# LayerNorm sums of a convolution branch: halves of each chunk added on VectorE before the matmuls

**Profile.** How to read it: one execution, slowest core, us unless ns; L and a number is a source line. 1 busy time by engine, 2 the same in 40 slices (tenths; PEclk the granted TensorE clock), 3 DMA queues, 4 the chain that set the end, 5 groups by cost and what they waited for, 6 DMA issues and landing times.

```text
span 652.6 us, 11399 instructions; the slowest of 8 cores (650.4 to 652.6 us)
## 1 busy us (share of the span) xinstructions
PE 623.9 (96%) x3719; PEld 289.4 (44%) x3719; DVE 328.4 (50%) x526; ACT 311.2 (48%) x538; POOL 109.2 (17%) x159
## 2 busy tenths in 40 slices
PE   6889999989999999989999999999999999999995
PEld 5434334344445545434444444444444444444442
DVE  6758675655244667564335333344444434444445
ACT  4697778664236568796774222212222221222234
POOL 7010000060002032140002111212121121212210
PEclk9999999999999999999999999999999999999999
DMA  8979607571654844069954901110040000511114
GB/s 226 318 221 133 220 1 112 83 114 34 155 118 100 178 106 108 17 115 160 171 96 70 124 2 26 73 65 33 34 134 39 21 33 33 162 65 65 49 49 161
DMA packets 22647, 65.63 MB, mean 101 GB/s; under 512 B 2624, under 2 KB 11072, under 8 KB 19648
## 3 DMA queue, kind: packets, MB, share of 16 engines
q0 software_dynamic: 8928, 27.27, 23.3%
q1 hardware_dynamic: 13520, 37.39, 20.1%
q10 hardware_dynamic: 144, 0.26, 0.1%
HBM read 71.07 MB, written 10.62 MB: 125 GB/s over the span
## 4 chain that ended last, share of the span: by engine, by line
PE 77%; ACT 8%; issue 4%; DMA 4%; DVE 4%; SPq 1%; POOL 0%; ACTq 0%; DVEq 0%; POOLq 0%
PE psum L349 46%; PE psum L620 13%; PE psum L642 8%; ACT arena L778 7%; DVE arena L1081 3%; DMA arena<-win 3%; DMA arena<-arena 1%; PE psum L555 1%; ACT L778 1%; PE psum L466 1%; PE psum L459 1%; PE psum L590 1%; PE psum L492 1%; PE psum L411 1%; PE psum L599 1%
## 5 line engine op out<-in xcount | busy, mean ns | idle before, releaser
L349 PE MATMUL psum<-arena 128*128 128x512 bf16 x1664 | 382.7, 379 | 2.4 <-ACT arena L778 2.2
L349 PEld LDWEIGHTS psum<-arena 128*128 128x128 bf16 x1664 | 159.8, 98 | 201.2 <-issue 14.7
L778 ACT ACTIVATE arena<-psum 128x512 bf16<-128x512 f32 (+1 forms) x260 | 144.7, 588 | 180.6 <-PE psum L349 166.8
L778 ACT ACTIVATE arena<-arena 128x512 f32<-128x512 f32 (+4 forms) x208 | 125.4, 625 | 128.9 <-DVE arena L1081 96.0
L1081 DVE TENSOR_TENSOR arena<-psum,arena 128x512 f32<-128x512 f32 (+3 forms) x143 | 105.2, 739 | 150.1 <-PE psum L620 59.3
L1081 DVE TENSOR_TENSOR arena<-arena 128x512 f32<-128x512 f32 (+3 forms) x119 | 78.3, 660 | 68.3 <-ACT arena L778 53.7
L620 PE MATMUL psum<-arena 128*128 128x512 bf16 x384 | 98.5, 379 | 0.0
L1489 POOL TENSOR_TENSOR arena<-arena 128x512 f32<-128x512 f32 (+4 forms) x66 | 59.5, 905 | 136.1 <-DVE arena L1089 132.2
L1089 DVE SCALAR_TENSOR_TENSOR arena<-psum,arena 128x512 f32<-128x512 f32 (+2 forms) x52 | 37.0, 712 | 51.5 <-PE psum L620 43.3
L620 PEld LDWEIGHTS psum<-arena 128*128 128x128 bf16 x384 | 37.6, 98 | 45.3
L642 PE MATMUL psum<-arena 128*128 128x512 bf16 x256 | 57.4, 379 | 0.0
(11 more groups left out here) (73 smaller groups left out, 232.9 us busy)
## 6 DMA issues: line engine op xcount, KB each, us to landing
arena<-win POOLq DMA_DIRECT2D x11, 1024.0 KB, 16.3
arena<-taps SPq DMA_DIRECT2D x32, 271.8 KB, 5.2
arena<-xtok SPq DMA_DIRECT2D x16, 512.0 KB, 5.8
arena<-xm SPq DMA_DIRECT2D x15, 512.0 KB, 14.8
out<-arena POOLq DMA_DIRECT2D x12, 512.0 KB, 3.0
arena<-win SPq DMA_DIRECT2D x8, 512.0 KB, 15.7
arena<-wo POOLq DMA_DIRECT2D x3, 1024.0 KB, 25.9
taps<-arena SPq DMA_DIRECT2D x16, 136.0 KB, 3.3
```

The lines of the kernel that those rows point to most:

```text
L349: ins = e.matmul(bank(b), lhsT=w[:, c, kc, :], rhs=src[:, kc, :], start=kc == 0, stop=kc == KC - 1)
L778: return e.activation(out=out, in_=in_, func=func, **kw)
```

**Old kernel.**

- median of 3 runs: 657.64 us (655.97 to 748.72)
- the profiled execution: time, span of its slowest core: 654.16 us, 652.6 us
- spans of the 8 cores: 650.4 to 652.6 us
- granted TensorE clock: 0.995 to 0.999 of full speed
- TensorE busy: 623.9 us (96%)
- VectorE busy: 328.4 us (50%)
- ScalarE busy: 311.2 us (48%)
- GpSimd busy: 109.2 us (17%)

**Reference program.**

```python
def layernorm(x, g, b):
    xf = x.astype(jnp.float32)
    mu = jnp.mean(xf, axis=-1, keepdims=True)
    var = jnp.mean(jnp.square(xf - mu), axis=-1, keepdims=True)
    y = (xf - mu) * lax.rsqrt(var + LN_EPS)
    return (y * g.astype(jnp.float32) + b.astype(jnp.float32)).astype(x.dtype)

def conformer_conv(u, b_glu, w_dw, b_dw, ln_g, ln_b):   # CONV_W = 512, CONV_K = 31
    u = u + b_glu
    a = u[..., :CONV_W] * jax.nn.sigmoid(u[..., CONV_W:])
    c = lax.conv_general_dilated(a, w_dw, window_strides=(1,), padding=[(CONV_K - 1, 0)],
                                 dimension_numbers=('NWC', 'WIO', 'NWC'),
                                 feature_group_count=CONV_W) + b_dw
    return jax.nn.silu(layernorm(c, ln_g, ln_b))

def reference(...):
    ...
        h = rmsnorm(x, norm_g[l])
        proj = h @ w_in[l]  # (B,S,IN_W)
        ...
        y_attn = (a * jax.nn.silu(g_attn)) @ w_o_attn[l]
        c = conformer_conv(u_conv, b_glu[l], w_dw[l], b_dw[l], ln_g[l], ln_b[l])
        y_conv = (c * jax.nn.silu(g_conv)) @ w_pw[l] + b_pw[l]
        ...
        y_cross = (m * jax.nn.silu(g_cross)) @ w_o_cross[l]
        gates = jax.nn.sigmoid(merge).reshape(B, S, N_BRANCH, D_MODEL)
        merged = gates[:, :, 0] * y_attn + gates[:, :, 1] * y_conv + gates[:, :, 2] * y_cross
        x = x + merged @ w_out[l]
    return rmsnorm(x, final_norm_g)
```

**Patch.** ScalarE's bf16 cast of each chunk is gone. VectorE adds the two f32 halves of the chunk to a bf16 tile of 256 columns (`halves_added`), ScalarE writes the squares in f32 instead of bf16, in two buffers, and VectorE adds the halves of those too (`squares_added`). The sums take one matmul for each chunk instead of two. Beside this, two pairs of weight loads share one semaphore each.

```diff
-    cbf = view(48128, [4, TG], BF)
-    csq = view(52224, [4, TG], BF)
+    c_halves = view(48128, [4, TU], BF)
+    sq_halves = view(50176, [4, TU], BF)
+    csq = [view(52224 + s * 2048, [TG], F32) for s in range(2)]
...
             def ln_stats(tg):
                 banks.open(e, ("mu", tg), 2, "lnmul", 4 * tg + 4)
                 for c in range(4):
-                    e.wait_ge(S("cbf"), 4 * tg + c + 1)
-                    for h in range(2):
-                        ins = e.matmul(bank(2, 0, TU), lhsT=onesm_ph, rhs=cbf[:, c, h * TU:(h + 1) * TU],
-                                       start=c + h == 0, stop=c + h == 4)
+                    e.wait_ge(S("sq_halves"), 4 * tg + c + 1)
+                    ins = e.matmul(bank(2, 0, TU), lhsT=onesm_ph, rhs=c_halves[:, c, :], start=c == 0, stop=c == 3)
                 ins.then_inc(S("bank2"), 1)
                 banks.open(e, ("ms", tg), 3, "var", tg + 1)
                 for c in range(4):
-                    for h in range(2):
-                        ins = e.matmul(bank(3, 0, TU), lhsT=onesm_ph, rhs=csq[:, c, h * TU:(h + 1) * TU],
-                                       start=c + h == 0, stop=c + h == 4)
+                    ins = e.matmul(bank(3, 0, TU), lhsT=onesm_ph, rhs=sq_halves[:, c, :], start=c == 0, stop=c == 3)
                 ins.then_inc(S("bank3"), 1)
...
             def conv_out(tg, c):
-                e.wait_ge(S("cfp"), 4 * tg + c + 1)
-                if tg > 0 and c == 0:
-                    e.wait_ge(*banks.full(("ms", tg - 1)))
-                act(csq[:, c, :], cfp[:, c, :], AF.Square)
-                act(cbf[:, c, :], cfp[:, c, :], AF.Identity).then_inc(S("cbf"), 1)
+                n = 4 * tg + c
+                e.wait_ge(S("cfp"), n + 1)
+                if n >= 2:
+                    e.wait_ge(S("sq_halves"), n - 1)
+                act(csq[c % 2], cfp[:, c, :], AF.Square).then_inc(S("csq"), 1)
...
+            def halves_added(tg, c):
+                if tg > 0 and c == 0:
+                    e.wait_ge(*banks.full(("ms", tg - 1)))
+                e.wait_ge(S("cfp"), 4 * tg + c + 1)
+                tt(c_halves[:, c, :], cfp[:, c, 0:TU], cfp[:, c, TU:], ALU.add)
+
+            def squares_added(tg, c):
+                e.wait_ge(S("csq"), 4 * tg + c + 1)
+                tt(sq_halves[:, c, :], csq[c % 2][:, 0:TU], csq[c % 2][:, TU:], ALU.add).then_inc(S("sq_halves"), 1)
...
                 for c in range(4):
                     conv_out(tg, c)
+                    halves_added(tg, c)
                     n = 4 * tg + c + 6
                     if n < 16:
                         glu(n // 4, n % 4)
                     elif n > 17:
                         qc_out(0, n - 18)
+                    squares_added(tg, c)
                     if tg > 0:
                         ln_gated(tg - 1, c)
                 ln_var(tg)
```

More of the change, by code:

```diff
@@ L523, in glu_halo @@
                 if c == 0:
-                    e.wait_ge(S("w_ug"), 16)
-                    e.wait_ge(S("w_ul"), 16)
+                    e.wait_ge(S("w_u"), 32)
                 b = banks.open(e, ("gh", c), c, "ahalo", c + 1)
@@ L627, in out_rows @@
                 if t == 0:
-                    e.wait_ge(S("wout0"), 16)
-                    e.wait_ge(S("wout1"), 16)
+                    e.wait_ge(S("wout"), 32)
                 for nh in range(2):
@@ L1550, in _ @@
             e.wait_ge(S("h"), 32)
-            load("w_ug", w_ug, win_d[3])
-            load("w_ul", w_ul, win_d[2])
+            load("w_u", w_ug, win_d[3])
+            load("w_u", w_ul, win_d[2])
             load("w_gc", w_gc, win_d[4])
@@ L1588, in _ @@
             for s in range(2):
-                load("wout%d" % s, wout[s], wout_d[:, :, s * 512:(s + 1) * 512])
+                load("wout", wout[s], wout_d[:, :, s * 512:(s + 1) * 512])
             for n in range(len(order)):
```

**Outcome.** About level: a run takes 0.26% more time than it did.

| | before | after |
|---|---|---|
| median, 20 runs each | 657.18 us | 658.13 us |
| ratio, 95% interval | 1 | 1.0026 (1.0015 to 1.0038) |
| spans of the 8 cores, profiled | 650.4 to 652.6 us | 653.9 to 655.5 us |
| TensorE busy | 623.9 us (96%) | 621.9 us (95%) |
| VectorE busy | 328.4 us (50%) | 341.2 us (52%) |

The kernel became slower by 0.26%, which is 1.7 us (1.0 to 2.5), well within 2%. In some executions, whatever the kernel, part of the cores run at a lower clock and the time is some per cent longer; every ratio here compares the other executions alone, which is why it is not the ratio of the two medians. The busy times are those of each kernel's slowest core in its profiled execution.

The account below looks back on a forecast made before the run. In the convolution's four token groups TensorE was taken as nearly always busy, VectorE deciding when late operands come. Terms: -1.3 (groups 0 and 1) + 1.3 (group 2) + 2 (group 3) = +2 us on 657.6, so 659.6 us, range 654.5 to 663.0.

Parts of the forecast that it names:

- Groups 0 and 1 give back 1.3 of 1.7 us: Convolution groups 0 and 1: slack between chunks lets removed sum matmuls return most of 1.7 us of TensorE, counted as 1.3.
- Group 2 loses 1.3 us: Convolution group 2: three and a half pairs of adds ahead of the sums cost about 2.2 us, less 0.9 saved: +1.3.
- Group 3 loses 2 us: Convolution group 3: late square and later adds delay the sums' last operand 2.5 to 3 us, less matmuls saved: +2.
- Later work is bound by TensorE and keeps it: After the convolution: TensorE sets the pace, so the net +2 us stays in the total time.
- An add costs 0.42 us, some 0.35 us of it not overlapped: VectorE, two 256-column adds per chunk: 0.42 us each, some 0.35 us not overlapped, 32 adds making 11 us.
- The way to the other side: All four groups: VectorE absorbs the adds in idle time, the whole 3.5 us of TensorE comes back, 654.1 us.

**Why the prediction was right.**

The forecast was 659.6 us, 2 us above the kernel before, made of less TensorE time in the early token groups and more waits for VectorE in the late ones. The measured change was +1.7 us (1.0 to 2.5) on 657.18 us.

**The main cause.** The change trades 32 sum matmuls of TensorE, 3.5 us, against 32 adds on VectorE, sixteen of which need a square that ScalarE makes in between. In token groups 2 and 3 VectorE was already late: its copy of a convolution chunk frees the bank that TensorE needs next, and its last add gives the sums their last operand. With the squares' add ahead of the next chunk's copy, VectorE idles for ScalarE (1.51 us in group 3) while a finished chunk lies in PSUM. On the slowest core TensorE's waits in the convolution rose from 1.3 to 6.3 us. With the old code put back in groups 2 and 3 alone, the kernel took 652.8 us, 0.43% under the kernel before; with only the squares' add moved behind the next chunk's copy and first add, the work unchanged, it took 655.1 us, 0.13% under it (0.29% under to 0.03% over), against 0.26% over for the change as it is. So 2.5 us, by the two intervals give or take 1.3 (an estimate), are due to where the squares' adds stand in VectorE's queue; the four convolution stretches, 2.6 us shorter in the mean of the eight cores, agree. In size that is the whole loss of 1.7 us and more, within wide limits.

**VectorE works its list in order.** In the Trainium skill, page "PSUM — Partial Sum Buffer", section "Engine vs sequencer instructions", the queues of ScalarE, VectorE and GpSimd are strictly first in, first out. The trace agrees: VectorE stood idle for 1.51 us before its add at 259.48 us, with convolution chunk 1 of group 3 ready for its copy since 255.

**Term by term.**

- *Groups 0 and 1 give back 1.3 of 1.7 us.* They gave all of it: 0.88 and 0.87 us. Projections of 3.6 us between the convolution chunks hide the adds, and the sums of group 1 had no wait for the last of them. The allowance of 0.4 us was needless.
- *Group 2 loses 1.3 us.* It lost 1.05 us. The mechanism, adds ahead of the sums' last operand less the matmuls saved, was right, and TensorE waited 2.18 us for that operand. The two sizes were off and cancelled in part: the seven adds were put at 2.2 us, though at the forecast's own 0.35 us each they make 2.45, and the last operand came 1.5 us later in the mean of the cores (22.37 us after the group's start against 20.84); of the 0.9 us saved only 0.5 lay behind that operand.
- *Group 3 loses 2 us.* It lost 3.2 us; this is the term that was mis-sized. The forecast had the squares' add wait for the square behind a swish, and that happened. It put the delay of the sums' last operand at 2.5 to 3 us; it was 3.6 us in the mean of the cores (21.24 us after the group's start against 17.67), and the matmuls saved behind it gave back 0.4 us. On the slowest core TensorE waited 1.56 us before the last convolution chunk and again 2.48 us for the sums.
- *Later work is bound by TensorE and keeps it.* Right for the merge, which takes 291.6 us in both. The stretch of cross-attention before it took 0.45 us more in the profiled executions. The sum of all stretches there, +3 us, is a mean over the cores, and the time is that of the slowest core. In timed runs listed core by core (22 of the kernel before, taken beside the experiments, and 14 of the changed kernel) the mean span rose by 2.9 us, from 652.1 to 654.9, and the slowest core's by 2.0, from 654.3 to 656.3. So that a net of +2 us, added up from stages, met the timed +1.7 so closely is partly luck: the stages themselves gave more.
- *An add costs 0.42 us, some 0.35 us of it not overlapped.* VectorE's busy time rose by 341.2 - 328.4 = 12.8 us, 0.40 us for each of the 32. The Trainium skill, page "VectorE: DVE Perf Modes", section "The TRN2 errata — SBUF-src ops pay a fixed extra latency per instruction", gives (N + 151)/0.96 ns for an f32 add of two tensors; the estimate for 256 columns is 424 ns, and the trace has 0.42 to 0.43 us.
- *The way to the other side, 3.5 us all won because VectorE absorbs the adds.* It did not come, and its size looks too large as well: with half of the sum matmuls left out and nothing added, the kernel won 2.2 us (1.2 to 3.2).

**What to carry to other kernels.**

Before moving work from a busy engine to an idler one, ask at each place in the program what that engine does next for the first: a share of 50% busy says nothing in a stage where its next copy frees a bank. An operation that needs a result of a third engine goes behind whatever others wait for, not in front; moving the squares' add so won 2.5 us here with the same instructions. A change can also be made only where there is slack: in two of four groups it made this kernel 2.8 us faster (1.8 to 3.9).

**What the runs showed of the hardware.**

TensorE's granted clock fell in short spells at the end of the convolution and at the start of cross-attention, in some profiled executions on few cores and in others on all. The granted clock is the number before the last two of each row below (after the busy times of PE, PEld, DVE, ACT and POOL come PEclk, the DMA share and GB/s). First the kernel with only the chunk's own halves added, core 3:
```profile
278.00:282.00 4.00, 1.92 (x7) 0.77 (x8) 1.33 (x2) 3.88 (x8) 3.59 (x6) 0.97 0.18 66
282.00:286.00 4.00, 4.00 (x13) 1.54 (x12) 2.64 (x4) 1.67 (x4) 2.42 (x5) 0.60 0.75 127
286.00:290.00 4.00, 3.15 (x13) 0.97 (x11) 1.81 (x4) 3.82 (x8) 0.75 (x2) 1.00 0.95 141
```
and the kernel before, core 1:
```profile
278.00:282.00 4.00, 2.37 (x10) 0.78 (x8) 2.65 (x5) 3.97 (x8) 2.46 (x4) 1.00 0.18 57
282.00:286.00 4.00, 3.58 (x16) 1.66 (x17) 2.15 (x4) 3.05 (x7) 1.56 (x4) 1.00 0.47 96
286.00:290.00 4.00, 3.02 (x12) 0.83 (x10) 2.99 (x5) 3.82 (x8) 2.73 (x6) 1.00 1.02 156
```
A mean of 0.60 over 4 us is most of it at the lower of the two levels, 1.2 GHz. Eight projection matmuls took 3.56 us there against 1.89 us at 2.4 GHz, 1.7 us more. Ahead of the spell TensorE had waited for ScalarE twice, 1.17 and then 1.85 us:
```profile
278.11 0.59 PE L597 MATMUL psum<-arena 128*128 128x512 bf16 x2 [1.17 <-ACT arena L775]
...
280.99 0.86 PE L588 MATMUL psum<-arena 128*128 128x512 bf16 x2 [1.85 <-ACT arena L775]
281.69 3.56 PE L349 MATMUL psum<-arena 128*128 128x512 bf16 x8
```
Between 264 and 300 us the clock was down to a mean of 0.95 on 2 cores of the kernel before, on all 8 of the changed kernel and of this one, on 7 of that with the later squares' add, on 6 of that with half the matmuls, and on 3 of that with the change in groups 0 and 1. The Trainium skill, page "TensorE: Matmul & The Clock Gate", section "What's actually happening", has a clock gate that goes by how busy TensorE has been; the rows agree that the spell follows a stretch in which it was half idle, but on core 1 of the kernel before a stretch much like it, 2.37 us busy of 4, was followed by none.

In the changed kernel such spells also followed the waits that the adds made: on four cores at 246 to 251 us, behind the sums of group 2, and on five at 267 to 274 us, behind those of group 3. The same place on core 1, with a spell,
```profile
246.32 0.27 PE L564 MATMUL psum<-arena 128*128 128x256 bf16 x1 [2.22 <-DVE arena L1076]
...
246.92 5.30 PE L350 MATMUL psum<-arena 128*128 128x512 bf16 x16
```
and on core 0, without one:
```profile
247.44 3.62 PE L350 MATMUL psum<-arena 128*128 128x512 bf16 x16
```
The spell behind the sums of group 2 cost nothing, as the waits ahead took it up: groups 2 and 3 together took 44.8 us on the two cores that had this spell alone there and on the three that had none, and core 1 does not wait before the last convolution chunk of group 3, where core 0 waits 1.57 us. On the three cores where a spell began before the sums of group 3 were done, the two groups took 45.2 to 45.3 us.

What a spell behind the convolution costs can be read from cores of one execution. The cross-attention stretch of the kernel before took 71.4 to 72.1 us on the six cores without a spell and 73.2 and 74.2 us on the two with one. With half of the sum matmuls left out it took 72.1 and 72.3 us on the two without and 73.8 to 74.1 us on the six with one; with the change in groups 0 and 1 alone, 71.7 to 72.2 us on five cores and 73.6 to 73.9 us on three. So a spell there goes with 1.6 to 1.9 us. In the changed kernel the stretch took 72.0 to 72.7 us on the five cores with the spell at 267 to 274 us, and 73.2 to 73.5 us on the three that had it at 284 to 289 us. Of the 1.2 us by which that stretch grew when half of the matmuls were left out, about 0.4 us is seen on the cores without a spell; the rest goes with six cores having one instead of two. Likewise, of the 1.8 us by which it grew with the chunk's own halves alone, about 0.4 us is seen between cores that both have a spell, and the rest goes with spells on all eight cores. The timed runs point the same way: the mean granted clock was 0.9966 in the kernel before and in that with the change in groups 0 and 1, 0.996 with half of the matmuls, 0.995 in the other two experiments and 0.994 in the changed kernel. What decides whether a spell comes was not tested; it stays open.
